# Hyena convolution: tokens split four ways, filter spectra double-buffered, products regrouped on VectorE

## What was changed

Tokens are split by their remainder r modulo 4, 128 tokens each. Four classes of 128 frequencies are obtained from one another by signs: the signal's transform is one matmul per (kind, r), eight in all, whose sums and differences VectorE forms (`signal_pair`, `four_classes`); the filter keeps 16 matmuls in the form of eight tiles. The inverse of a channel tile is eight matmuls of 128 columns, after a folding on VectorE (`folded`) that takes the place of the even/odd step in `multiply`. The filter spectra have two buffers (xn and a new `spectrum2`, 8 x 512 columns), and the whole filter of step i+1 is transformed while VectorE multiplies step i; transposes for step i+1 follow at once. Products run over all 512 channels, in the last step over two halves of 256. x is written to DRAM at the layer's start and read back in the third step, and its room holds the magnitudes. Taps of step i+2 are made before the inverse of step i. The scaled z is read and overwritten in place.

```diff
+FWD = [("cos", r, 1) for r in range(4)] + [("sin", r, 1) for r in range(4)] + [
+    ("cos", 2, -1), ("cos", 3, -1), ("sin", 1, -1), ("sin", 2, -1)]
+SIGNAL_PAIRS = ((("cos", 0), ("cos", 2)), (("sin", 0), ("sin", 2)), (("cos", 1), ("cos", 3)), (("sin", 1), ("sin", 3)))
+FILTER_PAIRS = (
+    (0, (("cos", 0, 1), ("cos", 2, 1)), (("cos", 1, 1), ("cos", 3, 1))),
+    (1, (("sin", 0, 1), ("sin", 2, 1)), (("sin", 1, 1), ("sin", 3, 1))),
+    (0, (("cos", 0, 1), ("cos", 2, -1)), (("sin", 3, 1), ("sin", 1, -1))),
+    (1, (("sin", 0, 1), ("sin", 2, -1)), (("cos", 1, 1), ("cos", 3, -1))))
+INVERSE_SLOTS = ((0, 1), (4, 6), (2, 3), (7, 5))
...
+        spectrum2 = sb("spectrum2", [P, 8, 512])
...
-        mags = u_tm
+        mags, mags2 = x[:, 0:4, :], x[:, 4:8, :]
+        partner = ctmp.rearrange("p a b c -> p (a b) c")
+        cross = TB("cross").rearrange("p (g c) -> p g c", g=3)
...
         pbuf = (zbias.rearrange("p a b -> p (a b)")[:, 0:T + 2], ctmp[:, 1].rearrange("p a b -> p (a b)")[:, 0:T + 2])
-        K = xn
...
+                def turns(i):
+                    o, c = i // 2, i % 2
+                    for r in range(4):
+                        b = open_aux()
+                        for ct in range(4):
+                            if o:
+                                pe.wait_ge(gated, n["gated"] + 4 * c + ct + 1)
+                            ins = nc.tensor.transpose(b[:, ct * P:(ct + 1) * P], hy[:, 16 + 4 * c + ct, r:T:4], ident[:])
+                        ins.then_inc(aux_full, 1)
+                    n["turned"] = aux.n
+
+                def signal_spectra():
+                    for t in range(n["turned"] - 4, n["turned"]):
+                        pe.wait_ge(aux_drained[aux.place(t)], aux.turn(t) + 1)
+                    for pair in SIGNAL_PAIRS:
+                        for kind, r in pair:
+                            mm(open_aux()[:], fwd[kind, r, 1], u_tm[:, r, :], start=True, stop=True).then_inc(aux_full, 1)
+
+                def inverse_tile(b, ct, r):
+                    for k in range(2):
+                        ins = mm(b[:, P * r:P * (r + 1)], U[:, INVERSE_SLOTS[r][k], ct * P:(ct + 1) * P], inv[:, r, k, :],
+                                 start=(k == 0), stop=(k == 1))
+                    return ins
+
+                def inverse(tiles_of, full_, cts):
+                    tiles = [tiles_of() for _ in cts]
+                    pe.wait_ge(prod_set, n["prod"] + 1)
+                    for b, ct in zip(tiles, cts):
+                        inverse_tile(b, ct, 0)
+                        inverse_tile(b, ct, 2)
+                    pe.wait_ge(prod_set, n["prod"] + 2)
+                    for b, ct in zip(tiles, cts):
+                        inverse_tile(b, ct, 1)
+                        inverse_tile(b, ct, 3).then_inc(full_, 1)
+                    n["prod"] += 2
...
                 filter_spectra()
+                magnitudes()
+                taps_of(1, w3)
                 pe.wait_ge(conv_done, 24 * (s + 1))
+                turns(0)
                 for i in range(4):
-                    o, c = i // 2, i % 2
-                    if i == 1:
-                        pe.wait_ge(*taps[1][0])
+                    signal_spectra()
                     if i < 3:
-                        taps_of((i + 1) % 2, taps[0] if i == 0 else taps[1][1])
-
-                    for pq in range(4):
-                        ts = slice(pq // 2 + 256 * (pq % 2), pq // 2 + 256 * (pq % 2) + 255, 2)
-                        b = open_aux()
-                        for ct in range(4):
-                            if o:
-                                pe.wait_ge(gated, n["gated"] + 4 * c + ct + 1)
-                            ins = nc.tensor.transpose(b[:, ct * P:(ct + 1) * P], hy[:, 16 + 4 * c + ct, ts], ident[:])
-                        ins.then_inc(aux_full, 1)
-                    last = aux.n - 1
-                    for t in range(last - 3, last + 1):
-                        pe.wait_ge(aux_drained[aux.place(t)], aux.turn(t) + 1)
-                    spectra(lambda kind: u_tm, (0, 1))
-
-                    if i < 3:
-                        n["filt"] += 4
-                        pe.wait_ge(filt_set, n["filt"])
-                        spectra(lambda kind: filt[:, kind], (0,))
+                        filter_spectra()
+                        magnitudes()
+                        turns(i + 1)
                     else:
                         begun = first_half(0) + first_half(1)
-                    for ct in range(4):
-                        if ct % 2 == 0:
-                            n["prod"] += 1
-                            pe.wait_ge(prod_set, n["prod"])
-                        b = open_acc() if i < 3 else open_aux()
-                        for p in range(2):
-                            for j in range(4):
-                                ft, kind = j // 2, j % 2
-                                ins = mm(b[:, 256 * p:256 * (p + 1)], U[:, 4 * ft + 2 * kind + p, ct * P:(ct + 1) * P],
-                                         inv[kind][:, p, ft, :], start=(j == 0), stop=(j == 3))
-                        ins.then_inc(acc_full if i < 3 else aux_full, 1)
+                    if i == 0:
+                        pe.wait_ge(*later[0])
+                    if i < 2:
+                        taps_of(i, later[1])
                     if i < 3:
-                        spectra(lambda kind: filt[:, kind], (1,))
-                        magnitudes()
+                        inverse(open_acc, acc_full, range(4))
+                    else:
+                        inverse(open_aux, aux_full, range(2))
+                        inverse(open_aux, aux_full, range(2, 4))
...
                 n["filt"] += 4
                 pe.wait_ge(filt_set, n["filt"])
-                spectra(lambda kind: filt[:, kind], (0, 1))
-                magnitudes()
+                for kind, even, odd in FILTER_PAIRS:
+                    for terms in (even, odd):
+                        b = open_aux()
+                        for j, term in enumerate(terms):
+                            ins = mm(b[:], fwd[term], filt[:, kind, term[1], :], start=(j == 0), stop=(j == 1))
+                        ins.then_inc(aux_full, 1)
...
                     signal(go(mags, filt[:, 0], ACT.Abs), abs_set)
-
+                    signal(go(mags2, filt[:, 1], ACT.Abs), abs_set)
...
+                def turned():
+                    for r in range(4):
+                        t = full(aux, aux_full)
+                        drain(go(u_tm[:, r, :], bank(t, aux=True)[:], ACT.Copy), t, True)
+
+                act.dma_start(x_keep.rearrange("(k p) t -> p k t", p=P), x[:]).then_inc(hy_x_out, 16)
...
                 for i in range(4):
-                    o, c = i // 2, i % 2
+                    spectra(4)
                     if i < 3:
-                        act.wait_ge(aux_full, aux.n)
-                        taps()
-                    for pq in range(4):
-                        t = full(aux, aux_full)
-                        drain(go(u_tm[:, pq, :], bank(t, aux=True)[:], ACT.Copy), t, True)
+                        magnitudes()
+                        spectra(4)
+                        aux.n += 1
+                        turned()
+                    if i == 2:
+                        act.dma_start(x[:], x_keep.rearrange("(k p) t -> p k t", p=P)).then_inc(hy_x_back, 16)
+                        for j in range(2):
+                            high_weights(starts[("hyena", s)] + 18 + j, out_hi[j])
                     if i == 3:
                         for m in range(4):
                             high_z(m)
-                    spectra(4)
+                        act.wait_ge(aux_full, aux.n)
+                        high_weights(starts[("hyena", s)] + 20, out_hi[2])
+                    for ct in range(2):
+                        scaled_rows(i, ct)
+                    if i < 2:
+                        taps()
+                    for ct in range(2, 4):
+                        scaled_rows(i, ct)
+                        if i == 3:
+                            high_z(4 + ct - 2)
                     if i < 3:
-                        act.wait_ge(aux_full, aux.n)
-                        magnitudes()
-                        spectra(2)
-                    for ct in range(4):
-                        m = 4 * c + ct
-                        if i == 3 and ct == 2:
-                            act.wait_ge(aux_full, aux.n)
-                            high_weights(starts[("hyena", s)] + 20, out_hi[2])
-                        n["zbias"] += 1
-                        if n["zbias"] > 2:
-                            act.wait_ge(gated, n["zbias"] - 2)
-                        signal(go(zbias[:, ct % 2, :], hy[:, 16 + m, :], ACT.Identity,
-                                  scale=V(f"hy_bias{s}", DT * o + m)), zbias_set)
-                        if i == 3 and ct >= 2:
-                            high_z(m - 2)
-                    if i < 3:
```

(118 more changed lines are left out.)

## The computation

```python
def hyena_filters(L, w1, b1, wi, bi, w3, freq):
    ...   # an MLP with sines over positions gives h, (L, 2 * HY_ORDER * D)
    h = h.reshape(L, 2, HY_ORDER, D) * decay[:, None, None, :]
    fwd, bwd = h[:, 0], h[:, 1]
    k = jnp.concatenate([fwd, jnp.zeros((1, HY_ORDER, D), f32), bwd[1:][::-1]], axis=0)
    return k / jnp.sum(jnp.abs(k), axis=0, keepdims=True)

def long_conv(u, kf):
    L = u.shape[1]
    U = jnp.fft.rfft(u, n=2 * L, axis=1)
    return jnp.fft.irfft(U * kf[None], n=2 * L, axis=1)[:, :L]

def hyena_mixer(xn, w_in, b_in, conv_w, conv_b, fw1, fb1, fwi, fbi, fw3, freq, fbias, w_out, b_out):
    p = xn @ w_in + b_in
    ...   # a short convolution of three taps
    x1, x2, v = jnp.split(p, 3, axis=-1)
    kf = jnp.fft.rfft(hyena_filters(L, fw1, fb1, fwi, fbi, fw3, freq), axis=0)
    z = v.astype(f32)
    for o, gate in enumerate((x1, x2)):
        z = gate.astype(f32) * (long_conv(z, kf[:, o]) + fbias[o].astype(f32) * z)
    return z.astype(xn.dtype) @ w_out + b_out
```

## Baseline

| | |
|---|---|
| median of 3 runs | 4452.16 us (4445.99 to 4461.49) |
| the profiled execution, its span | 4437.2 us |
| busy in the span: PE, DVE, ACT, POOL | 4169.9, 2225.3, 1236.0, 1445.5 us |
| share of the chain that ended last: PE, DVE | 80%, 14% |
| 210 to 240 us: PE, DVE busy, granted clock | 26.11, 25.80 us, 0.99 |
| 240 to 270 us: PE, DVE busy, granted clock | 28.44, 15.08 us, 0.95 |
| 270 to 300 us: PE, DVE busy, granted clock | 27.07, 24.30 us, 1.00 |
| 360 to 390 us: PE, DVE busy, granted clock | 26.60, 22.45 us, 0.83 |

### Profiler output for the unedited kernel

One profiled execution on the slowest core, in us unless ns is written; L12 is line 12 of the kernel. 1 busy time (PEld: TensorE's weight loads), 2 busy tenths in 40 slices (PEclk: granted clock), 3 DMA queues, 4 the chain that ended last, 5 costly groups with the idle time before them and its releaser, 6 DMA issues.

```text
span 4437.2 us, 48379 instructions
## 1 busy us (share of the span) xinstructions
PE 4169.9 (94%) x19126; PEld 3108.9 (70%) x19126; DVE 2225.3 (50%) x3267; ACT 1236.0 (28%) x1725; POOL 1445.5 (33%) x834
## 2 busy tenths in 40 slices
PE   7999999999999699999999999989998999998999
PEld 6656888656788488877557887566666666685887
DVE  6567435365424652465774444556663357404322
ACT  3322212135222322233233222322322224422221
POOL 3311344200344144434123442357574000231343
PEclk9999999999999899999999998989999879999999
DMA  6200232210232123221003222121212121221232
GB/s 181 76 16 23 111 105 88 105 48 28 101 115 77 70 96 118 81 77 67 28 29 131 99 90 68 43 60 31 60 30 57 59 77 60 74 95 62 90 105 76
DMA packets 96913, 333.75 MB, mean 75 GB/s; under 512 B 44336, under 2 KB 47536, under 8 KB 67888
## 3 DMA queue, kind: packets, MB, share of 16 engines
q1 hardware_dynamic: 87968, 311.85, 20.2%
q10 hardware_dynamic: 8720, 18.82, 1.7%
HBM read 317.53 MB, written 13.11 MB: 75 GB/s over the span
## 4 chain that ended last, share of the span: by engine, by line
PE 80%; DVE 14%; ACT 2%; POOL 2%; issue 1%; DMA 0%; SPq 0%; DVEq 0%; ACTq 0%; POOLq 0%
PE bank L903 16%; PE bank L904 16%; PE bank L905 16%; PE bank L1340 5%; PE bank L867 4%; PE bank L1107 3%; PE bank L1057 2%; PE bank L1320 1%; PE bank L1641 1%; PE bank L1081 1%; PE bank L1640 1%; PE bank L1662 1%; PE bank L1572 1%; PE bank L1601 1%; DVE work L2598 1%
## 5 line engine op out<-in xcount | busy, mean ns | idle before, releaser
L782 POOL TENSOR_TENSOR w_lo<-ring,w_hi 128x2048 fp32r<-128x2048 f32 (+2 forms) x200 | 777.2, 3886 | 1509.6 <-ACT w_hi L1777 1483.1
L903 PE MATMUL bank<-x_hi,w_hi 128*128 128x512 f32 x1584 | 618.2, 390 | 7.5 <-POOL w_lo L782 7.5
L905 PE MATMUL bank<-x_hi,w_lo 128*128 128x512 f32 x1584 | 616.9, 389 | 0.0
L904 PE MATMUL bank<-x_lo,w_hi 128*128 128x512 f32 x1584 | 616.7, 389 | 0.0
L1777 ACT ACTIVATE w_hi<-ring 128x2048 fp32r<-128x2048 f32 (+2 forms) x200 | 322.0, 1610 | 712.8 <-PE bank L905 711.9
L903 PE MATMUL bank<-h_hi,w_hi 128*128 128x512 f32 x960 | 373.9, 389 | 0.4
L904 PE MATMUL bank<-h_lo,w_hi 128*128 128x512 f32 x960 | 373.5, 389 | 0.0
L905 PE MATMUL bank<-h_hi,w_lo 128*128 128x512 f32 x960 | 373.4, 389 | 0.0
L903 PEld LDWEIGHTS bank<-x_hi,w_hi 128*128 128x128 f32 x1584 | 297.8, 188 | 70.6 <-POOL w_lo L782 9.2
L905 PEld LDWEIGHTS bank<-x_hi,w_lo 128*128 128x128 f32 x1584 | 297.6, 188 | 62.1
L904 PEld LDWEIGHTS bank<-x_lo,w_hi 128*128 128x128 f32 x1584 | 297.8, 188 | 61.5
(11 more groups left out here) (468 smaller groups left out, 7666.1 us busy)
## 6 DMA issues: line engine op xcount, KB each, us to landing
ring<-stream SPq DMA_DIRECT2D x212, 1024.0 KB, 4.8
ring<-stream SPq DMA_DIRECT2D x64, 704.0 KB, 4.0
ring<-stream SPq DMA_DIRECT2D x36, 512.0 KB, 3.6
xn<-first_mods SPq DMA_DIRECT2D x8, 1024.0 KB, 6.9
ring<-stream SPq DMA_DIRECT2D x4, 1088.0 KB, 5.0
bias_rows<-work ACTq DMA_DIRECT2D x1, 4096.0 KB, 46.4
work<-bias_rows ACTq DMA_DIRECT2D x1, 3072.0 KB, 11.2
tab<-tabs ACTq DMA_DIRECT2D x1, 2624.0 KB, 16.8
```

The lines of the kernel that those rows point to most:

```text
L782: nc.gpsimd.tensor_tensor(w_lo[:, j % 2, 0:cols], ring[:, k % RING, 0:cols], w_hi[:, j % 2, 0:cols], ALU.subtract).then_inc(wlo_set, 1)
L903: mm(b[:], hi[:, at + k, :], rhs_hi, start=(k == 0), stop=False)
L904: mm(b[:], hi[:, at + k, :], rhs_lo[:, k, :], start=False, stop=False)
L905: ins = mm(b[:], lo[:, at + k, :], rhs_hi, start=False, stop=(k == kt - 1))
```

## Expected

VectorE, at about 47 us per step, was to replace TensorE as the limit. The last inverse would end near 407 us instead of 432.3, 25 us per layer, 50 us for both, giving 4402 us, range 4380 to 4430.

## On the chip

The edit cost 0.73% of the run time.

The changed kernel takes 4485.32 us (4480.33 to 4490.73, 4 runs) against 4454.77 us for the kernel before in the same set of runs; the ratio is 1.0073, 95% interval 1.0054 to 1.0092. It is slower by about 30 us, where 4402 us was forecast. The profiled execution of the changed kernel has a span of 4488.9 us at a mean granted clock of 0.936; that of the kernel before had 4437.2 us at 0.958, so the two traces lie somewhat further apart than the medians.

A forecast was written before the change was run, and what follows sets the result against it.

The forecast's parts named there:

- TensorE's work: Per convolution step, signal transform from 32 to 16 records saves 7.1 us, cheaper inverse records another 7: about 43 us.
- The first two steps: First two convolution steps of each Hyena layer: 53 us each against 61.5, VectorE work about 47 us plus waits.
- The last step: Fourth convolution step: products by halves take 28 us, then about 4 us of inverse is left, where 8.88 us followed.
- Parking x: Writing x out and reading it back: off the path, with the whole layer to go, over 50 us to return.
- The third and fourth step's VectorE: Third convolution step 51 us against 61.5, fourth step's products by halves 28 us, with VectorE as the limit.
- The rival that was named: TensorE gaps lower its clock to 1.2 GHz every step: some 15 us net each, about 4,500 us; slower 0.03.

## Afterwards

### Why the prediction was wrong

The forecast was 4402 us: TensorE's work falls, VectorE becomes the limit with steps of 53, 53 and 51 us and a last one of 28 us of products and 4 us of inverse, and parking x is free. It came out at 4485 us. The largest single cause of the slowdown against the kernel before is an order: in the last convolution step VectorE forms the low parts z_lo of the first four tiles of z behind the products and no longer ahead of them, while TensorE's queue has the first halves of the output projection, which need them, in front of the inverse. With these four subtractions put ahead of the products and nothing else altered the kernel took 4459.88 us, 25 us less than the changed kernel's 4485.32.

- **TensorE's work, right.** The forecast had the signal's transform fall to half and the inverse from 0.25 to 0.14 us a record. A layer's forward transforms went from 114.0 to 85.5 us and its inverse from 64.0 to 31.4 us, about 61 us per layer against a forecast of 57.
- **The first two steps, nearly right.** 53 us each were forecast, 55.05 us were measured, against 61.5 before. About 35 us of a step's chain run through VectorE; most of the rest is TensorE's transposes, taps and inverse, in a row as forecast. Two things lengthen it, and they nearly tie. 7 us were forecast for the taps, and they took 8.89 and 8.68 us, at a granted clock of 0.50 (1.2 GHz) when they began; in the changed kernel's trace the chain goes through them. GpSimd's multiplication by the decay also runs beside VectorE there and stretches two operations of 1.24 us to 3.27 us; they end at 275.4 us, with the inverse under way since 273.25 us and not held up. In the kernel with all three of the losses below taken away the taps of the first step took 8.29 us, three operations were stretched, and the chain went through those instead, for 54.84 us a step. So to take away one of the two would gain little, and no run separates them.
- **The last step, wrong: the failed step is "about 4 us of inverse is left after them".** It took the inverse to follow the products at once. TensorE executes its queue in order, and ahead of the inverse stood 48 matmuls that waited for z_lo. In the kernel before, VectorE made these z_lo before the step's transforms, so that the matmuls filled TensorE's wait for the products. In the changed kernel TensorE was idle for 36.85 us, then did 13 us of projection with the products ready, then all of the inverse, with VectorE idle for 13.64 us. From the last product to the end of the inverse 20.9 us passed (437.36 to 458.22 us), where about 4 were forecast. In layer 0 the last z_lo came 13.3 us later than with the subtractions in front. The diff showed it: the loop over `low_z` stands in unchanged lines, and what moved is the products, from below it to above it.
- **Parking x, wrong: "off the path".** The transfer's time is off the path, its issue was not. In layer 0 ScalarE sat 18.84 us in the issue of the 2,048 KB write, behind 4,096 KB sent to the same queue 2 us earlier, and the first rounding of weights, which TensorE waits for, slid from 39.38 to 58.39 us. With the write issued at the seventh weight block the kernel took 4466.04 us, 19 us less, with the same bytes moved. In layer 3, where the queue was empty, the issue took 0.37 us.
- **The third and fourth step's VectorE, mis-sized.** 51 us and 28 us were forecast, 57.1 and 34.6 us measured. The terms took VectorE's operations at about the length they have alone. Three subtractions of 4.6 us on GpSimd, for the low parts of the output weights, now fall among the products and each delays VectorE by 4.2 to 4.4 us; before, one such delay per layer lay on the chain (an operation of 4.89 us whose like take 0.69). With these three cut to 64 of 2,048 columns, which leaves out the low part of those weights, on top of the other two repairs, the kernel went from 4443.26 to 4413.64 us. This takes away more than the change brought, since one delay a layer was there before it. The last step's products still took 30.4 us then and not 28, and the third step 51.4 us, with 4.00 us of it spent waiting for the inverse. The Trainium skill, page "SBUF — State Buffer", section "SBUF: two separate sides", calls the port pair that the two engines share "an exclusive lock, not a bandwidth split", which an operation of VectorE with two SBUF inputs needs against a GpSimd operation that reads SBUF, and which the one that starts first keeps to its end. By that rule, the trace agrees: the VectorE operation that started at 377.65 us behind GpSimd's start at 376.66 us took 5.41 us where its like takes 1.23 us.
- **The sum.** 25.4 us (z_lo), 19.3 us (issue) and 29.6 us (GpSimd) add to 74 us of the 83 us between forecast and result; taken away together they gave 71.7 us. With all three taken away the kernel stands at 4413.64 us, inside the range that was given. The last 11.6 us were not taken apart by a run; in this kernel's trace the first two steps still take 54.84 us each in layer 0 in place of 53, which would be about 7 us in both layers (an estimate from layer 0). The forecast's listed terms are also short of its own sum: from the taps at 197 us they reach 386 us, not 407, and the 21 us between stand in no term. That was not the error, since in the changed kernel 20.8 us lay between the taps and the first products (214.80 to 235.57 us).
- **The rival that was named, in small part.** The forecast's way to a slower kernel was a granted clock of 1.2 GHz in every step, with some 15 us net per step, for about 4,500 us. The result came near that time, but by other causes. The clock did fall in every step of layer 0: it was 0.50 from 260 to 265, from 310 to 320, from 370 to 380 and from 410 to 430 us. What this cost on the path was small in the first two steps, at most 1.9 and 1.7 us for the taps, since the clock was back at 1.00 for the inverse and the signal transform. In the last step it fell within the 36.85 us of idle time, and putting the subtractions in front removed that idle stretch and 25 us; of these 25 us the low clock itself is a small part, since it cost the first seven matmuls behind the idle stretch 3.12 us in place of about 1.6 in layer 0. With the subtractions in front the granted clock still was 0.66 between 420 and 430 us, where TensorE had little to do, at no visible cost.

### What to carry to other kernels

When a block of work on one engine is moved or merged, go through each other engine's queue in order and ask what stands in front of the next thing that is on the path, and what that waits for: filler work placed in a gap turns into a delay once its own input comes late. A transfer is off the path only if its issue is too; put it where its queue is empty, not behind a large one. When VectorE becomes the limit, a GpSimd operation beside a VectorE operation with two SBUF inputs is to be charged to VectorE at nearly its full length (here 4.2 of 4.6 us), and best placed where VectorE waits anyway. Work taken from TensorE leaves gaps, and where the granted clock falls in them the next matmuls take longer (8.9 in place of 7.0 us for the taps).

### What the runs showed of the hardware

The issue of one DMA by ScalarE took 18.84 us when a 4,096 KB transfer was under way in its queue, and 0.37 to 0.39 us without one. GpSimd's subtraction of 128x2048, 4.6 us, delayed a VectorE operation with two SBUF inputs by 4.2 us, while ScalarE beside it went on undelayed: its roundings at that time took 3.85 us for two, as elsewhere. An FP32 record of 128 columns costs 31.4/256 = 0.12 us against 0.25 us for 256 columns and 0.445 us for 512, so that halving the columns of the inverse halved its time. Sixteen records of 512 columns took 7.0 us at a granted clock of 1.00 and 8.89 us where the clock began at 0.50 (1.2 GHz), after a stretch of 10 us (250 to 260 us) in which TensorE had been busy for 5.40 us.
